# Six probability buffers in three attentions, and two weight slots split inside the loop of one of them

**Profiler page.** The page is one execution under the profiler, slowest core; times in us unless marked ns, Lnnn a source line. Parts: engine busy times, 40 slices in busy tenths (PEclk is TensorE's granted clock), DMA queues, the critical chain, the costliest instruction groups (busy, mean ns, idle before and its releaser), DMA issues.

```text
span 2774.3 us, 30469 instructions
## 1 busy us (share of the span) xinstructions
PE 2612.4 (94%) x12593; PEld 2141.7 (77%) x12593; DVE 1845.6 (67%) x1909; ACT 1436.1 (52%) x1495; POOL 179.5 (6%) x179
## 2 busy tenths in 40 slices
PE   6999995999999999999998999799999999799998
PEld 5788774878787878777776887597887888688886
DVE  4655565878888888888797556755555554654644
ACT  4444344767676766667675443643443442544442
POOL 2200120000000000000000001100000003600000
PEclk9999997999999999999999999999999999999999
DMA  6555443999899999999998554154555546443651
GB/s 238 176 198 188 166 152 128 364 308 366 306 366 315 366 312 366 305 353 331 322 354 298 182 182 146 67 212 155 195 182 176 203 167 166 153 168 136 215 188 67
DMA packets 451172, 640.76 MB, mean 231 GB/s; under 512 B 16084, under 2 KB 358144, under 8 KB 451024
## 3 DMA queue, kind: packets, MB, share of 16 engines
q1 hardware_dynamic: 444528, 618.52, 65.3%
q0 software_dynamic: 6496, 20.20, 2.4%
HBM read 637.61 MB, written 1.05 MB: 230 GB/s over the span
## 4 chain that ended last, share of the span: by engine, by line
PE 83%; DVE 10%; ACT 4%; DMA 1%; issue 1%; POOL 1%; SPq 0%; DVEq 0%
PE bank L481 25%; PE bank L483 25%; PE bank L482 25%; DVE part_lo L470 5%; ACT part_hi L462 2%; PE bank L981 1%; PE bank L800 1%; PE bank L652 1%; PE bank L493 1%; PE bank L829 1%; PE bank L1023 1%; DMA raw<-in_w_in_dram 1%; DMA raw<-in_c_w_in_dram 1%; DVE x_rows L1967 1%; POOL rstd L2023 1%
## 5 line engine op out<-in xcount | busy, mean ns | idle before, releaser
L470 DVE TENSOR_TENSOR part_lo<-raw,part_hi 128x2048 fp32r<-128x2048 f32 x587 | 1334.4, 2292 | 402.5 <-ACT part_hi L462 402.1
L462 ACT ACTIVATE part_hi<-raw 128x2048 fp32r<-128x2048 f32 x587 | 1107.0, 1910 | 34.6 <-DMA raw<-in_c_w_in_dram 17.8
L481 PE MATMUL bank<-part_hi,x_hi 128*128 128x512 f32 x1088 | 442.9, 407 | 18.5 <-DVE part_lo L470 14.8
L483 PE MATMUL bank<-part_hi,x_lo 128*128 128x512 f32 x1088 | 433.1, 398 | 0.0
L482 PE MATMUL bank<-part_lo,x_hi 128*128 128x512 f32 x1088 | 432.6, 398 | 0.0
L481 PE MATMUL bank<-part_hi,hT_hi 128*128 128x512 f32 x888 | 349.8, 394 | 19.2 <-DVE hT_lo L1451 18.9
L481 PE MATMUL bank<-part_hi,expert_in_hi 128*128 128x512 f32 x896 | 364.2, 406 | 1.6 <-DVE expert_in_lo L1451 1.6
L483 PE MATMUL bank<-part_hi,expert_in_lo 128*128 128x512 f32 x896 | 355.3, 397 | 0.0
L482 PE MATMUL bank<-part_lo,expert_in_hi 128*128 128x512 f32 x896 | 355.2, 396 | 0.0
L483 PE MATMUL bank<-part_hi,hT_lo 128*128 128x512 f32 x888 | 349.8, 394 | 0.0
L482 PE MATMUL bank<-part_lo,hT_hi 128*128 128x512 f32 x888 | 348.2, 392 | 0.0
(11 more groups left out here) (261 smaller groups left out, 2665.0 us busy)
## 6 DMA issues: line engine op xcount, KB each, us to landing
raw<-in_exp_w_gate_dram SPq DMA_DIRECT2D x224, 512.0 KB, 4.9
raw<-in_exp_w_up_dram SPq DMA_DIRECT2D x224, 512.0 KB, 6.6
raw<-in_exp_w_down_dram SPq DMA_DIRECT2D x112, 1024.0 KB, 7.1
raw<-in_ffn_w_gate_dram SPq DMA_DIRECT2D x110, 512.0 KB, 3.8
raw<-in_ffn_w_up_dram SPq DMA_DIRECT2D x110, 512.0 KB, 5.2
raw<-in_ffn_w_down_dram SPq DMA_DIRECT2D x55, 1024.0 KB, 4.9
raw<-in_w_in_dram SPq DMA_DIRECT2D x20, 1024.0 KB, 5.3
raw<-in_mem_w_kv_dram SPq DMA_DIRECT2D x16, 1024.0 KB, 5.0
```

Source lines behind the costliest of these rows:

```text
L462: p.nc.scalar.activation(p.part_hi[i][:, :], p.raw[i][:, :], ACT.Copy).then_inc(*self.rounded.step((name,)))
L470: p.nc.vector.tensor_tensor(p.part_lo[i][:, :], p.raw[i][:, :], p.part_hi[i][:, :].bitcast(F32), ALU.subtract).then_inc(*self.split.step(( ...
L481: nc.tensor.matmul(out, stat_hi, move_hi, start=start, stop=False, skip_group_check=True)
L483: return nc.tensor.matmul(out, stat_lo, move_hi, start=False, stop=stop, skip_group_check=True)
```

**Starting point.**

- time, median of 3 runs: 2777.14 us (2775.4 to 2777.79)
- the profiled execution, its own time: 2775.51 us
- its span: 2774.3 us
- TensorE matmul busy: 2612.4 us (94%)
- VectorE busy: 1845.6 us (67%)
- ScalarE busy: 1436.1 us (52%)
- mean of 16 DMA engines, busy share by queue 1: 65.3%
- chain of waits that ended last: TensorE 83%, VectorE 10%, ScalarE 4%

**Computes.**

```python
def mixer_c(h, w_in, w_out, rpb):
    q, k, v = jnp.split(h @ w_in, 3, axis=-1)
    ...
        s = jnp.einsum('bwhd,bawjhd->bhwaj', q_r, k_nb).astype(jnp.float32) * scale
        s = s + bias.astype(jnp.float32)[None]
        p = jax.nn.softmax(s.reshape(B, C_HEADS, GRID_W, kh * kw), axis=-1)
        p = p.reshape(B, C_HEADS, GRID_W, kh, kw).astype(v.dtype)
        return jnp.einsum('bhwaj,bawjhd->bwhd', p, v_nb)
    ...
    return o @ w_out
```

**Modification.** There are six probability buffers in place of four, in all three kinds of attention; the memory for them comes from moving the 4 KB of `y1` behind the ring. In the neighbourhood attention, slots 10 and 11 (the second keys) are rounded and subtracted in steps 0 and 1 of the loop and no longer ahead of it, and the slots after them go to later steps. The diff, cut to its core:

```diff
+PROB = 6
...
-        y1_at = at[0]
-        at[0] += 4096
...
-        y0_at = at[0]
-        at[0] += 4096
+        y0_at, y1_at = at[0], at[0] + 4096
+        at[0] += 8192
...
-            ("p3", [P, TT, T], F32, None),
+            ("p3", [P, TT, T], F32, None), ("p4", [P, TT, T], F32, None), ("p5", [P, TT, T], F32, None),
...
+    def prob(self, tensors):
+
+        return [tensors[f"p{i}"] for i in range(PROB)]
...
-                                         prob[i % 4][:, qt, kt * P:(kt + 1) * P], p.const("identity"))
+                                         prob[i % PROB][:, qt, kt * P:(kt + 1) * P], p.const("identity"))
...
-    p.ring.round(slots[10], slots[11])
-    act_attention(p, st, c_heads(p, st), PAIRS, [g[f"p{i}"] for i in range(4)], [g["pT0"], g["pT1"]], g["cat_hi"],
-                  {0: lambda: p.ring.round(slots[12]), 1: lambda: act_transposed_half(p, st, "qT", 8, 0, 2),
-                   2: lambda: (act_transposed_half(p, st, "kT", 10, 0, 3), p.ring.round(slots[13])),
+    act_attention(p, st, c_heads(p, st), PAIRS, p.prob(g), [g["pT0"], g["pT1"]], g["cat_hi"],
+                  {0: lambda: p.ring.round(slots[10]),
+                   1: lambda: (p.ring.round(slots[11]), act_transposed_half(p, st, "qT", 8, 0, 2)),
+                   2: lambda: (act_transposed_half(p, st, "kT", 10, 0, 3), p.ring.round(slots[12])),
                    3: lambda: act_transposed_half(p, st, "qT", 8, 1, 2),
-                   4: lambda: (act_transposed_half(p, st, "kT", 10, 1, 3), p.ring.round(slots[14])),
-                   6: lambda: p.ring.round(slots[15])})
+                   4: lambda: (act_transposed_half(p, st, "kT", 10, 1, 3), p.ring.round(slots[13])),
+                   5: lambda: p.ring.round(slots[14]), 6: lambda: p.ring.round(slots[15])})
...
-            if i >= 4:
-                dve.wait_ge(*p.t.at("p_turned", st, i - 4))
+            if i >= PROB:
+                dve.wait_ge(*p.t.at("p_turned", st, i - PROB))
...
-    p.ring.subtract(*slots[4:12])
-    dve_attention(p, st, c_heads(p, st), PAIRS, HD ** -0.5, [g[f"p{i}"] for i in range(4)], g["cat_hi"], g["cat_lo"],
-                  {1: lambda: p.ring.subtract(slots[12]), 3: lambda: p.ring.subtract(slots[13]),
+    p.ring.subtract(*slots[4:10])
+    dve_attention(p, st, c_heads(p, st), PAIRS, HD ** -0.5, p.prob(g), g["cat_hi"], g["cat_lo"],
+                  {0: lambda: p.ring.subtract(slots[10]), 1: lambda: p.ring.subtract(slots[11]),
+                   2: lambda: p.ring.subtract(slots[12]), 4: lambda: p.ring.subtract(slots[13]),
                    5: lambda: p.ring.subtract(slots[14]), 7: lambda: p.ring.subtract(slots[15])})
```

More of the change, by code:

```diff
@@ L280, in place_memory @@
             ("p0", [P, TT, T], F32, None), ("p1", [P, TT, T], F32, None), ("p2", [P, TT, T], F32, None),
-            ("p3", [P, TT, T], F32, None), ("pT0", [P, TT, T], F32, None), ("pT1", [P, TT, T], F32, None),
+            ("p3", [P, TT, T], F32, None), ("p4", [P, TT, T], F32, None), ("p5", [P, TT, T], F32, None),
+            ("pT0", [P, TT, T], F32, None), ("pT1", [P, TT, T], F32, None),
             ("rot", [P, TT, 12, HD], F32, None), ("scratch", [P, TT, 960], F32, None),
@@ L888, in pe_ab @@
     pe.wait_ge(*p.s.at("proj", st, 2, 1))
-    pe_attention(p, st, ab_heads(p, st), PAIRS, [g[f"p{i}"] for i in range(4)], [g["pT0"], g["pT1"]],
+    pe_attention(p, st, ab_heads(p, st), PAIRS, p.prob(g), [g["pT0"], g["pT1"]],
                  {1: [lambda: two((4, 5))], 2: [lambda: two((0, 1))], 3: [lambda: two((2, 3))],
@@ L918, in pe_c @@
     }
-    pe_attention(p, st, c_heads(p, st), PAIRS, [g[f"p{i}"] for i in range(4)], [g["pT0"], g["pT1"]], meanwhile)
+    pe_attention(p, st, c_heads(p, st), PAIRS, p.prob(g), [g["pT0"], g["pT1"]], meanwhile)
     pe_out_projection(p, st, 12, g["cat_hi"], g["cat_lo"], early=True)
@@ L939, in pe_mem @@
     meanwhile = {b: pe_transposed_half(p, st, 10, b, 2 + b, "qT") for b in range(2)}
-    pe_attention(p, st, mem_heads(p, st), SINGLES, [g[f"p{i}"] for i in range(4)], [g["pT0"], g["pT1"]], meanwhile)
+    pe_attention(p, st, mem_heads(p, st), SINGLES, p.prob(g), [g["pT0"], g["pT1"]], meanwhile)
     pe_out_projection(p, st, 12, g["cat_hi"], g["cat_lo"])
@@ L1227, in act_attention @@
         for i in items[j] if j < m else ():
-            hd, P_ = heads[i], prob[i % 4]
+            hd, P_ = heads[i], prob[i % PROB]
             act.wait_ge(*p.v.at("biased", st, i))
@@ L1322, in act_ab @@
     act.wait_ge(*p.rows_landed.at("k_gain"))
-    act_attention(p, st, ab_heads(p, st), PAIRS, [g[f"p{i}"] for i in range(4)], [g["pT0"], g["pT1"]], g["cat_hi"],
+    act_attention(p, st, ab_heads(p, st), PAIRS, p.prob(g), [g["pT0"], g["pT1"]], g["cat_hi"],
                   {1: lambda: (heads_turned(1, 4, 2), heads_turned(1, 5, 3)),
@@ L1371, in act_mem @@
     p.ring.round(slots[12])
-    act_attention(p, st, mem_heads(p, st), SINGLES, [g[f"p{i}"] for i in range(4)], [g["pT0"], g["pT1"]], g["cat_hi"],
+    act_attention(p, st, mem_heads(p, st), SINGLES, p.prob(g), [g["pT0"], g["pT1"]], g["cat_hi"],
                   {0: lambda: act_transposed_half(p, st, "qT", 10, 0, 2),
@@ L1712, in dve_attention @@
                 made = nc.vector.tensor_tensor_reduce(
-                    out=rows(prob[i % 4][:, qt, :]), in0=rows(p.bank[4 + i % 2][:, qt * T:(qt + 1) * T]), in1=bias,
+                    out=rows(prob[i % PROB][:, qt, :]), in0=rows(p.bank[4 + i % 2][:, qt * T:(qt + 1) * T]), in1=bias,
                     scale=-scale, scalar=3e38 if hd["sink"] is None else hd["minus_sink"], op0=ALU.add, op1=ALU.min,
@@ L1717, in dve_attention @@
         for i in items[j - 1] if 1 <= j <= m else ():
-            P_, total = prob[i % 4], p.att_stats[:, i, 1, :]
+            P_, total = prob[i % PROB], p.att_stats[:, i, 1, :]
             dve.wait_ge(*p.s.at("soft", st, i))
@@ L1804, in dve_ab @@
     p.ring.subtract(slots[7])
-    dve_attention(p, st, ab_heads(p, st), PAIRS, HD ** -0.5, [g[f"p{i}"] for i in range(4)], g["cat_hi"], g["cat_lo"],
+    dve_attention(p, st, ab_heads(p, st), PAIRS, HD ** -0.5, p.prob(g), g["cat_hi"], g["cat_lo"],
                   {0: lambda: (rotate(1, 0), rotate(1, 1)), 4: lambda: p.ring.subtract(slots[8]),
@@ L1829, in dve_mem @@
     p.ring.subtract(*slots[8:13])
-    dve_attention(p, st, mem_heads(p, st), SINGLES, (D // MEM_HEADS) ** -0.5, [g[f"p{i}"] for i in range(4)], g["cat_hi"],
+    dve_attention(p, st, mem_heads(p, st), SINGLES, (D // MEM_HEADS) ** -0.5, p.prob(g), g["cat_hi"],
                   g["cat_lo"], {2: lambda: p.ring.subtract(slots[13]), 3: lambda: p.ring.subtract(slots[14]),
```

**Predicted.** TensorE was taken to bound the kernel (busy 94% of the span). Last pair's scores about 12 us later, slower clock +3, first mixture -3: +12 us, less 2 for overlaps, gave 2787 us, range 2778 to 2796.

**Effect.** The kernel now needs 0.72% more time.

The changed kernel takes 2796.36 us (median; 2794.75 to 2798.09) against 2776.9 us for the kernel before: 19.5 us more. The ratio of the runs is 1.0072, with a 95% interval of 1.0059 to 1.0085.

The account below looks back on a forecast made before the run.

Parts of the forecast that it names:

- The three waits of TensorE: Neighbourhood loop: gaps of about 6.5 us before the scores of steps 3 and 5, about 7 us in step 5.
- a new wait of 2.72 us (forecast 2.6): Neighbourhood loop, steps 0 and 1: the larger of two smaller new gaps, 2.6 us.
- the other small one, forecast at 1.5 us: Neighbourhood loop, steps 0 and 1: the lesser of two smaller new gaps, 1.5 us.
- about 12 us: Neighbourhood attention: the last pair's scores come about 12 us later, the gain at the start already used up.
- the start's gain of 8 us: Neighbourhood attention's start: second scores about 5.5 us earlier, and about 2.7 us of slow clock may go: some 8 us.
- Slower clock behind the new gaps adds about 3: Neighbourhood attention: a slower TensorE clock behind the new gaps costs about 3 us.
- the start's slow clock of some 2.7 us: Neighbourhood attention's start: the slow clock behind the 7.39 us gap, about 2.7 us, may go as well.
- The gain of the buffers: First mixture's attention: six probability buffers shrink waits for a turned buffer, such as 2.43 us, giving about 3 us.
- The 2 us taken off for overlaps that couldn't be seen: Whole sum: 2 us taken off the +12 us for overlaps the forecast could not see.

**Why the prediction was right about the mechanism and short in the size.**

Forecast were 2787 us, 10 us slower than before; measured were 2796.36 us, 19.5 us slower than the 2776.9 us before and just outside the range of 2778 to 2796. The neighbourhood attention's loop over pairs of heads accounts for all of it: from before to after it grew by 20.80 us, of which 13.06 us are TensorE waiting and 7.74 us the same matmuls at a slower clock. The waiting was forecast well, the clock was not.

**The main cause, as forecast.** The change puts the rounding of a weight slot on ScalarE and the subtraction that needs it on VectorE into the same step of the loop, and the rounding stands behind work that ends with TensorE's own step: in steps 2 and 4 behind the evacuation of kT (the copy of the next keys out of PSUM), in step 5 behind the copies of the turned probabilities. VectorE then holds back the bias of the next pair of heads, which stands behind the subtraction, and with it TensorE's next scores, which wait for that bias. The three waits of TensorE that this makes were forecast at 6.5, 6.5 and 7 us and measured 6.60, 6.28 and 6.55 us, where 0.73, 0.73 and 2.37 us stood. Two runs show that this is the cause: with the three roundings alone moved to the step before, the kernel took 2775.26 us (ratio 0.9993 to the kernel before), and with the new order of roundings and subtractions but only four buffers 2795.91 us, all of the loss.

**The waits in sum, near the forecast.** At the start of the loop the wait of 7.39 us ahead of the second scores fell to 2.18 us, and a new wait of 2.72 us (forecast 2.6) stands a little later; the other small one, forecast at 1.5 us, did not appear. All waits together put the last pair's scores 13.1 us later, counted from the first scores. The forecast's "about 12 us" is not the same sum: its new waits come to 20.3 us, and the start's gain of 8 us that it takes off holds 2.7 us of clock. Its waits alone come to 14.8 us. (With the slower clock the last pair's scores came 19.56 us later: 73.18 us after the first scores against 53.62.)

**The step that failed: the clock.** "Slower clock behind the new gaps adds about 3", it was put, with the start's slow clock of some 2.7 us counted as gone: about 0.3 us in all. Measured, the same matmuls of the neighbourhood loop were busy 63.22 us in place of 55.48, 7.74 us more. Two things were wrong in it. The start of the loop did not come back to the full clock: behind the short wait of 2.18 us, with a wait of 2.94 us and 1.13 us of work ahead of it, the second scores still took 2.08 us. And behind the three long waits not only the scores (2.08 us) but the weighing of the values ran at about half speed (1.97, 1.97 and 1.85 us against 1.08), and behind the second of them the turning of the probabilities too (1.97 us against 1.09), which is itself a link of the chain that makes the third wait. Behind the new wait of 2.72 us the scores still took 1.14 us, but the weighing and turning after them 1.53 and 1.97 us. The weighing (bank<-pT) and turning (bank<-consts,p), by the timeline, in the kernel before:

```profile
2402.26 1.08 PE L829 MATMUL bank<-pT,v_att 128*64 128x256 f32 x8
2403.27 1.09 PE L813 MATMUL bank<-consts,p 128*128 128x128 f32 x8
```

and in the changed kernel, behind the three long waits:

```profile
2407.14 1.97 PE L833 MATMUL bank<-pT,v_att 128*64 128x256 f32 x8
...
2433.07 1.97 PE L833 MATMUL bank<-pT,v_att 128*64 128x256 f32 x8
2434.97 1.97 PE L817 MATMUL bank<-consts,p 128*128 128x128 f32 x8
...
2445.50 1.85 PE L833 MATMUL bank<-pT,v_att 128*64 128x256 f32 x8
```

The stretch behind one of these waits, by the trace of the changed kernel, in the columns stretch, length, busy times of five engines, granted clock, DMA share and GB/s:

```profile
2405.00:2406.50 1.50, 1.37 (x6) 1.27 (x8) 1.43 (x5) 1.40 (x6) 1.42 (x2) 0.50 0.00 0
```

0.50 is the lower of the clock's two levels, 1.2 GHz. With matmuls that nobody reads put into the three waits, TensorE was busy in most of them while they stayed as long; its other matmuls were then busy about 55 us and not 63.22, the loop took 82.93 us and not 89.26, and the kernel 2791.09 us. So at least 6 of the 20.8 us that the loop lost are clock and not waiting.

**The gain of the buffers, mis-sized for the same reason.** From two more probability buffers 3 us were forecast in the mixture's attention. TensorE's idle time in its loop fell by 3.15 us, from 17.67 to 14.52, as forecast, but its busy time rose by 2.59 us with the granted clock down from 0.90 to 0.83, and 0.56 us were left. This was no accident of one trace: in all four kernels with six buffers the scores behind a wait of 1.93 us took 1.62 to 1.72 us, and in both with four buffers, behind a longer wait of 2.43 us, 1.13 or 1.14 us. The six buffers alone took 2775.03 us, a ratio of 0.9998 to the kernel before (0.9988 to 1.0007), which by itself would not exclude 3 us.

**The 2 us taken off for overlaps that couldn't be seen** had no row behind them, and it was luck that they fit: the waits did come to 1.7 us less than the forecast's own figures for them, mostly because the one of 1.5 us did not appear. Idle 13.1, clock 7.7, mixture -0.6 and the rest of the span -0.5 make the 19.7 us of the two spans; the forecast's sum, taken apart in the same way, was 12.8 of waits (the 2 us taken off), 0.3 of clock and -3 of mixture. What it lacked is clock: 7.4 us in the neighbourhood loop, and in the mixture's loop the 2.4 us of gain that slower matmuls took back.

**What to carry to other kernels.**

In a loop that every engine walks in its own program order, a wait costs what stands behind it and not what it is for: a subtraction that waits for a rounding of the same step holds up the bias that was ready long ago. Put the producer at least one step before its consumer; here, moving three roundings on one engine by one step was worth some 20 us (2796.36 to 2775.26 us). And price a gap on TensorE with the matmuls that follow it: here 13.1 us of added idle time brought 7.7 us of slower clock with them, and 3.15 us of idle time saved elsewhere brought 0.56.

**What the runs showed of the hardware.**

The length of a wait alone does not tell whether the clock falls behind it. A wait of 2.37 us stood before the last pair's scores in the neighbourhood loop of three kernels, with the same work ahead of it: the scores behind it took 1.14 us in the kernel before, 1.62 us with six buffers alone and 2.08 us with the three roundings moved. And a wait of 2.18 us, with one of 2.94 us and 1.13 us of work just ahead, had scores of 2.08 us behind it in the changed kernel, while 2.12 us, with 1.32 us and the same work ahead, had 1.13 us behind it in the kernel with the roundings moved. So the gain of a shorter gap near this size is not to be counted on to the microsecond; what decided in each of these cases stays open. The Trainium skill's page "TensorE: Matmul & The Clock Gate", section "Part 1: The HAM clock gate", says that the number of slow matmuls varies between runs of one and the same kernel. No run here shows that, with one trace to a kernel; the scores of 1.14, 1.62 and 2.08 us behind equal waits are in line with it.

Useless work can make a kernel faster: 132 matmuls more in the three waits of the changed kernel took 6.33 us off its loop, with a granted clock of 0.96 over the loop where it was 0.83. The same page and section of the Trainium skill give TensorE two levels, full and half rate, by how busy it has been. The traces agree: 0.50 behind a long wait, and the higher mean with the waits filled.
